# Second mixer of a two-layer trunk: a new order for weight rounding, convolution and gate

## The diff under test

In a pair, ScalarE rounds the next x tile's weights (`hi_s(4 + 2j)`) ahead of the copies out of the bank, and VectorE makes their low part (`lo_s(4 + 2j)`) ahead of the taps. The gate's tanh of z goes ahead of the convolution's tanh, and the gate itself is made while VectorE waits for the latter. The combination of the pair before goes ahead of the next z tile's low part. The last pair's gate, rounding, low part and combination go into their own pair, out of the next group's start. The first pair of the first group keeps its order. TensorE transposes x at step 5 of the next tile in place of step 3.

```diff
@@ ScalarE, start of a group
-                    z_tanh_s(3, Turn(g, 10, -10))
-                    hi_s(1, t10)
                     decays(-1, t4)
                     square(-2, t4)
+                    hi_s(2, t10)
                     evac_conv(0, 0, t10, t6)
                     state_evac(-1, t4)
-                    hi_s(2, t10)
@@ ScalarE, each pair
+                    early = not (first and j == 0)
+                    if early:
+                        hi_s(4 + 2 * j, t10)
                     evac_conv(2 + 2 * j, 2 + j, t10, t6)
                     if j > 0:
                         state_evac(j - 1, t4)
-                    hi_s(4 + 2 * j, t10)
+                    if not early:
+                        hi_s(4 + 2 * j, t10)
...
+                    if early:
+                        z_tanh_s(j, t10)
                     conv_tanh(2 + j, t6)
+                    if not early:
+                        z_tanh_s(j, t10)
+                    hi_s(5 + 2 * j, t10)
                     if j > 0:
                         cb_by_dt(j, t1, t4)
                     if j < PAIRS - 1:
-                        z_tanh_s(j, t10)
-                        hi_s(5 + 2 * j, t10)
@@ VectorE, start of a group
-                    z_gate_s(3, Turn(g, 10, -10), Turn(g, 4, -4))
-                    lo_s(1, t10)
-                    combine(-2, t4)
                     x_weighted(-1, t4)
                     decay_args(-1, t4)
                     cb_diagonals(-1, t4)
-                def b_middle():
-                    state_low(-1, t4)
-                    lo_s(2, t10)
...
-                    conv(0, 0, 32, 1, t10, t6, none, b_t, none, mid=b_middle)
+                    lo_s(2, t10)
+                    conv(0, 0, 32, 1, t10, t6, none, b_t, none, mid=lambda: state_low(-1, t4))
@@ VectorE, each pair
+                    early = not (first and j == 0)
+                    if early:
+                        lo_s(4 + 2 * j, t10)
                     conv(2 + 2 * j, 2 + j, j, 4, t10, t6,
-                         none if first and j == 0 else lambda j=j: lo_s(4 + 2 * j, t10), x_c, x_free,
+                         (lambda j=j: z_gate_s(j, t10, t4)) if early else none, x_c, x_free,
                          mid=(lambda j=j: state_low(j - 1, t4)) if j > 0 else None)
-                    if j < PAIRS - 1:
-                        z_gate_s(j, t10, t4)
+                    if j == PAIRS - 1:
+                        combine(j - 1, t4)
+                        lo_s(5 + 2 * j, t10)
+                    else:
+                        if not early:
+                            z_gate_s(j, t10, t4)
...
+                        if j > 0:
+                            combine(j - 1, t4)
                         lo_s(5 + 2 * j, t10)
...
-                        if j > 0:
-                            combine(j - 1, t4)
@@ TensorE
-                        if k == (9 if first and p == 0 else 3):
+                        if k == (9 if first and p == 0 else 5):
                             turn_x(p, t4, idx, t6)
```

## The computation

```python
z, xbc, dt = split(t @ w_in)                  # 2048 -> 4096 + 6144 + 128
xbc = silu(conv_centred(xbc, conv_w, conv_b)) # 5 taps along the tokens
xs, B, C = split(xbc)
# for each direction, chunk by chunk:
w = (C @ B.T)[..., None] * exp(seg)
y = w @ (xs * dt) + (C @ state) * exp(cs)
state = state * exp(cs_last) + B.T @ (xs * dt * tail)
out = rms_norm((d * xs + y_fwd + y_bwd) * silu(z), gn_w) @ w_out
```

## Where the time went without the edit

| what | value |
|---|---|
| time, median of 3 | 2072.31 us (2070.05 to 2072.87) |
| profiled execution, its own time / span | 2073.99 us / 2072.1 us |
| busy: PE, DVE, ACT, POOL | 97%, 71%, 47%, 33% |
| chain that ended last: PE, DVE, ACT | 85%, 7%, 2% |
| one rounding (L353, ScalarE), mean | 1912 ns |
| one low part (L357, VectorE), mean | 2378 ns |
| one mix (L728, GpSimd), mean | 2395 ns |
| granted clock, whole span | 0.990 |

### One profiled run, no edit

One profiled execution on the slowest core, in us unless ns is written; L12 is line 12 of the kernel. 1 busy time (PEld: TensorE's weight loads), 2 busy tenths in 40 slices (PEclk: granted clock), 3 DMA queues, 4 the chain that ended last, 5 costly groups with the idle time before them and its releaser, 6 DMA issues.

```text
span 2072.1 us, 31012 instructions
## 1 busy us (share of the span) xinstructions
PE 2016.3 (97%) x10458; PEld 1676.1 (81%) x10458; DVE 1464.6 (71%) x2076; ACT 967.8 (47%) x1398; POOL 673.7 (33%) x568
## 2 busy tenths in 40 slices
PE   5999999999999999999999999999999999999998
PEld 3567888888888888878878888888888888888886
DVE  5238777778777777773348878787878787787544
ACT  3145444445445444553355445445444545456443
POOL 1026666666656565635100111111212111110011
PEclk8999999999999999999999999999999999999999
DMA  9996666666676666655353554454454645556654
GB/s 352 323 278 142 175 183 179 166 166 180 175 178 180 169 175 176 164 140 164 102 152 100 148 153 129 135 152 127 136 155 110 166 116 147 139 150 198 226 183 154
DMA packets 422706, 349.23 MB, mean 169 GB/s; under 512 B 13600, under 2 KB 366464, under 8 KB 422016
## 3 DMA queue, kind: packets, MB, share of 16 engines
q1 hardware_dynamic: 397552, 273.43, 45.6%
q0 software_dynamic: 19968, 70.26, 14.0%
q10 hardware_dynamic: 5136, 4.89, 0.7%
HBM read 344.21 MB, written 4.33 MB: 168 GB/s over the span
## 4 chain that ended last, share of the span: by engine, by line
PE 85%; DVE 7%; DMA 3%; ACT 2%; issue 2%; SPq 1%; POOL 0%; DVEq 0%; ACTq 0%; POOLq 0%
PE bank L373 22%; PE bank L377 21%; PE bank L375 21%; DMA arena<-in_na_ada_w_dram 3%; PE bank L2305 3%; PE bank L2307 2%; PE bank L2306 2%; DVE w_lo L357 2%; PE bank L2109 1%; PE bank L2243 1%; PE bank L2224 1%; DVE arena L1649 1%; PE bank L2238 1%; PE bank L2024 1%; PE bank L1997 1%
## 5 line engine op out<-in xcount | busy, mean ns | idle before, releaser
L373 PE MATMUL bank<-act_hi,w_hi 128*128 128x512 f32 (+1 forms) x2448 | 905.3, 370 | 10.6 <-DVE w_lo L357 6.1
L377 PE MATMUL bank<-act_hi,w_lo 128*128 128x512 f32 (+1 forms) x2448 | 888.4, 363 | 0.0
L375 PE MATMUL bank<-act_lo,w_hi 128*128 128x512 f32 (+1 forms) x2448 | 887.7, 363 | 0.0
L357 DVE TENSOR_TENSOR w_lo<-arena,w_hi 128x2048 fp32r<-128x2048 f32 x184 | 437.5, 2378 | 205.7 <-ACT w_hi L353 147.9
L373 PEld LDWEIGHTS bank<-act_hi,w_hi 128*128 128x128 f32 x2448 | 462.7, 189 | 95.9 <-issue 14.5
L377 PEld LDWEIGHTS bank<-act_hi,w_lo 128*128 128x128 f32 x2448 | 462.3, 189 | 73.4
L375 PEld LDWEIGHTS bank<-act_lo,w_hi 128*128 128x128 f32 x2448 | 463.1, 189 | 68.5
L620 POOL TENSOR_TENSOR acc<-acc,arena 128x512 f32<-128x512 f32 x224 | 331.4, 1479 | 125.2 <-ACT arena L858 116.0
L353 ACT ACTIVATE w_hi<-arena 128x2048 fp32r<-128x2048 f32 x138 | 263.8, 1912 | 83.7 <-PE bank L2307 70.3
L858 ACT ACTIVATE arena<-arena,cond_c 128x512 f32<-128x512 f32 x256 | 171.3, 720 | 269.8 <-POOL acc L620 153.6
L1416 DVE SCALAR_TENSOR_TENSOR arena<-arena,cond_c 128x512 f32<-128x512 f32 x240 | 253.1, 1055 | 61.8 <-DMA arena<-in_ssd_ada_w_dram 40.6
(11 more groups left out here) (253 smaller groups left out, 2162.4 us busy)
## 6 DMA issues: line engine op xcount, KB each, us to landing
arena<-in_ssd_w_in_dram SPq DMA_DIRECT2D x81, 1024.0 KB, 6.0
arena<-in_na_w_in_dram SPq DMA_DIRECT2D x58, 1024.0 KB, 7.1
arena<-in_ssd_ada_w_dram POOLq DMA_DIRECT2D x96, 512.0 KB, 4.1
arena<-in_na_ada_w_dram SPq DMA_DIRECT2D x64, 512.0 KB, 8.1
arena<-in_ssd_w_out_dram SPq DMA_DIRECT2D x32, 1024.0 KB, 5.1
arena<-in_na_ada_w_dram POOLq DMA_DIRECT2D x32, 512.0 KB, 4.2
arena<-in_na_w_out_dram SPq DMA_DIRECT2D x16, 1024.0 KB, 6.3
arena<-cs_scr SPq DMA_DIRECT2D x64, 256.0 KB, 5.3
```

The costliest lines, as they stand in the source:

```text
L357: nc.vector.tensor_tensor(w_lo[:, n0 % 2, :], raw[slot], w_hi[:, n0 % 2, :].bitcast(F32), ALU.subtract).then_inc(s_lo, 1)
L373: nc.tensor.matmul(out[:, 0:cols], hi[:, w], act_hi3[:, k, 0:cols], start=(k == 0), stop=False)
L375: nc.tensor.matmul(out[:, 0:cols], hi[:, w], act_lo3[:, k, 0:cols], start=False, stop=False)
L377: mm = nc.tensor.matmul(out[:, 0:cols], lo[:, w], act_hi3[:, k, 0:cols], start=False, stop=(k == KT - 1))
```

## Timing with the edit

New time over old: 1.0019, so close to no change.

The changed kernel takes 2075.79 us (median of 21 runs) against 2072.03 us for the kernel before (21 runs); the ratio is 1.0019, with a 95% interval of 1.0012 to 1.0025. A small gain was forecast, with a range up to 2074.5 us; 3.8 us were lost. Two of the 21 runs took 4077 and 4958 us; the ratio leaves disturbed runs out.

What follows compares the result with a forecast made beforehand. TensorE was taken to bound the kernel in the second mixer, where the change acts. A removed wait gaining about 4.6 us, less perhaps 2 us returned by waits beside GpSimd's mix, gave 2069.6 us, range 2065.5 to 2074.5.

Steps and rivals of the forecast that it cites:

- The removed wait: Second mixer, steady group: 0.71 us wait for low weights before the second pair's x tile goes; seven groups, about 4.6 us.
- The sum: State's low part: rounding 1.92, halving 2.28, two taps 1.56, own 0.41 us; ends near 1444.9, within 0.2 us of need.
- a delay by GpSimd: Second pair's halving, where GpSimd's mix still runs: wait up to half a microsecond once a group, returning perhaps 2 us.
- no gain: First group, VectorE already late: the wait only moves from the tile to the products.
- The way to the other side: All 31 sets of products wait about 0.3 us for state's low part: 9 us against 4.6 gained, 2077 us.
- the middle class: Whole kernel: time within 0.2% of the kernel before, chance 0.49.
- The rest: Later transposition and combination moved ahead: should cost TensorE nothing, both keep microseconds of slack.

## Afterwards

### Why the prediction was wrong

**The main cause.** The products of state and C wait for the state's low part, which the change puts behind an early weight halving of 2.3 to 2.8 us and two convolution taps. With the state's copy out of its bank and its low part moved ahead of the convolution's copies and taps, and nothing else altered, the kernel took 2067.7 us: 8.1 us less than the changed kernel and 4.4 us less than the one before. What was meant to gain did gain; one small operation left behind it turned the gain into a loss.

**The removed wait: right, a little large.** Forecast: the wait of 0.7 us for the first pair's low weights goes, 4.6 us in seven groups. It went. It was worth 0.58 us of the group's time in each of six groups and 0.14 us in the last, 3.6 us.

**The halving taken as undisturbed in three places of four: the step that failed.** The sum put the end of the state's low part within 0.2 us of the products' start, with 2.28 us for the halving. It charged a delay by GpSimd to the second pair alone, up to half a microsecond once a group, 2 us in all, and nothing to the other products. The path was the right one. In the second pair the halving took 2.82 us beside GpSimd's mix, and the products came 0.56 us later against their x tile than before, in a typical later group; over six groups that is 3.4 us, not 2. But in the group's three other places, too (third pair, fourth pair, next group's start), an operation of GpSimd, its sum of squares, ran into the early halving. It took 2.50 to 2.55 us in 17 of these 18 places, and the products came 0.19, 0.11 and 0.10 us later, 2.6 us over six groups. Together that is 0.96 us a group, where the removed wait gave back 0.58 us; a group went from 98.1 to 98.5 us.

The changed kernel shows the other case as well. In the first group's three later places the halving ran clear of GpSimd and took 2.29 us; the low part came 0.14 to 0.21 us ahead of its need, and the products lost nothing. So the sum was right for an undisturbed halving and left no room for a disturbed one. No run took GpSimd's operations away, so their part rests on this comparison. Even where no wait shows, about 0.1 us is lost: the products' first weights are no longer loaded ahead of the matmuls, and the run of six takes 0.98 us from first start to last end in place of 0.88 us.

**The first group "no gain": wrong by 1.8 us.** It was expected that its wait would only move from the weight tile to the products. The products' wait grew from 0.87 to 3.13 us, and the tile's 2.12 us went. But behind that one long wait TensorE's granted clock stood at 0.50 and the matmuls started 0.43 us apart where 0.23 is usual. From these products to the next the changed kernel took 21.6 us, against 20.0 us with the state's low part moved ahead, where the clock stayed at 1.00. So 1.6 us of what the removed wait gave was spent again. With the first group alone put back in the old order, it took 102.4 us in place of 104.5 us, and the kernel 2073.9 us.

**The way to the other side was named and given too little weight.** It was said that all the products might wait about 0.3 us each and make the kernel slower, 9 us against 4.6. That is what happened in kind: about 1.0 us a group in six groups, 6 us, and 1.8 us in the first group, against 3.6 us gained. That sums to 4.2 us; the medians differ by 3.8 us. The chance given for slower by over 0.2% was 0.18; the measured 0.19% lies just inside the middle class, which had 0.49, but on the slow side and past the end of the range.

**The rest was harmless, as forecast.** With the early halving kept in the first pair alone, and the gate in the wait for the tanh, the combination ahead and the transposition at step 5 left in, the kernel took 2068.5 us, 3.6 us under the one before.

### What to carry to other kernels

When a long operation is put earlier on an engine, list what now stands behind it and who needs each of those results when: here a 0.41 us subtraction lost 3 us of slack and became the new limit, and moving it alone was worth 8 us. Where a sum ends within a few tenths of a microsecond of the need, look at every place for what else may lengthen a step of it, here another engine's operation at the same time, and multiply what that costs by the number of places. In a startup group, where an engine is already late, a joined wait can cost more than the same idle time in two parts: here 3.13 us in one piece cost 1.6 us of slow clock behind it, and 0.87 and 2.12 us apart cost none.

### What the runs showed of the hardware

- A halving on VectorE (two inputs of 128x2048 from the on-chip buffer) took 2.28 us alone and 2.82 us when its first 0.66 us overlapped GpSimd's two-input mix (1438.65 to 1441.05). The Trainium skill, "GPSIMD Engine Reference", section "Specifications", says that GpSimd's buffer interfaces are shared with VectorE and that they contend where VectorE has two such inputs. The trace agrees: 0.54 us longer for 0.66 us of overlap. No run here removes the overlap alone, but halvings of the changed kernel that ran clear of GpSimd took 2.29 us.
- In these traces the one that started second was held up. With the state's low part moved ahead of the taps, GpSimd's sum of squares (0.73 us elsewhere) began 0.31 us behind a halving's start and took 2.79 us, until 0.59 us behind the halving's end. That halving took 2.51 us, as did one of the changed kernel that overlapped the mix by as much and nothing else (0.36 us, at 1834.1 us):

```profile
1456.82 2.40 POOL L728 TENSOR_TENSOR arena<-arena 128x1024 f32<-128x1024 f32 x1 [17.19 <-ACT arena L1060]
1458.86 2.51 DVE L357 TENSOR_TENSOR w_lo<-arena,w_hi 128x2048 fp32r<-128x2048 f32 x1 [2.18 <-ACT w_hi L353]
1459.17 2.79 POOL L734 TENSOR_TENSOR acc<-acc,arena 128x256 f32<-128x256 f32 x1
```

- TensorE's granted clock went to 0.50 (1.2 GHz) behind an idle stretch of 2.93 us and was back at 1.00 by 1154 us. Behind two shorter idle stretches of 0.67 and 1.67 us, with products between them, and behind the single idle stretch of 1.49 us in the run with the state's low part moved ahead, the stretches read 1.00. The Trainium skill, "TensorE: Matmul & The Clock Gate", Part 1, says that an idle array falls to the lower of two clocks, which agrees.
